# A kernel of three layers of work, two of them with experts: where the gathered spare steps stand in the expert loop

## What was changed

One line is different. It gives the sequence of steps in both expert loops, on all engines.

```diff
-ORDER = [s for j in range(SPARE) for s in (2 * j, 2 * j + 1, STATIC + j)]
+ORDER = [s for j in range(SPARE + 1) for s in ([2 * j, 2 * j + 1] if j < SPARE else []) + ([STATIC + j - 1] if j else [])]
```

## The computation

```python
def hier_moe(h, w_group, b_group, w_expert, b_expert, w1, w3, w2):
    ...
    combine = jnp.sum(jax.nn.one_hot(expert_id, MOE_EXPERTS, dtype=jnp.float32) * weights[..., None], axis=1)
    hid = jax.nn.silu(jnp.einsum('td,edf->tef', t, w1)) * jnp.einsum('td,edf->tef', t, w3)
    hid = hid * combine.astype(hid.dtype)[:, :, None]
    y = jnp.einsum('tef,efd->td', hid, w2)
```

## Where the time went without the edit

| what | before |
|---|---|
| median of three runs | 3377.06 us (3374.76 to 3378.51) |
| profiled execution | 3376.94 us, its span 3375.0 us |
| PE busy | 3218.1 us (95%), 13516 instructions |
| DVE busy | 1758.0 us (52%) |
| ACT busy | 883.8 us (26%) |
| chain that ended last | PE 63%, DVE 5%, DMA 2% |
| L941 (first product of a step) in that chain | 2% of the span |
| plain queue q1 | 348.01 MB, 32.6% of 16 engines |
| gathering queue q0 | 19.98 MB, 1.7% of 16 engines |
| transfer of one expert into the arena | 1536.0 KB, 44 of them |

### One profiled run, no edit

The page is one execution under the profiler, slowest core; times in us unless marked ns, Lnnn a source line. Parts: engine busy times, 40 slices in busy tenths (PEclk is TensorE's granted clock), DMA queues, the critical chain, the costliest instruction groups (busy, mean ns, idle before and its releaser), DMA issues.

```text
span 3375.0 us, 36879 instructions
## 1 busy us (share of the span) xinstructions
PE 3218.1 (95%) x13516; PEld 2059.5 (61%) x13516; DVE 1758.0 (52%) x3507; ACT 883.8 (26%) x1774; POOL 285.6 (8%) x246
## 2 busy tenths in 40 slices
PE   7988998999998998999999999999999999999998
PEld 4743653787744554565555555555554666878887
DVE  2254235787723336887444454444468854454554
ACT  2241221344321221154232131111111623222212
POOL 1200430243200430000000000000000000000000
PEclk9999998999999998999999999999999999999999
DMA  8646877533356874101111112222222111223231
GB/s 268 215 159 220 318 287 239 168 98 97 87 179 224 318 287 132 44 20 49 43 38 50 50 44 57 67 58 57 56 65 68 41 52 50 75 69 88 81 88 63
DMA packets 418495, 394.01 MB, mean 117 GB/s; under 512 B 27888, under 2 KB 353648, under 8 KB 410896
## 3 DMA queue, kind: packets, MB, share of 16 engines
q1 hardware_dynamic: 384768, 348.01, 32.6%
q10 hardware_dynamic: 15120, 23.68, 2.2%
q0 software_dynamic: 18432, 19.98, 1.7%
HBM read 440.78 MB, written 31.52 MB: 140 GB/s over the span
## 4 chain that ended last, share of the span: by engine, by line
PE 63%; DVE 5%; DMA 2%; ACT 1%; issue 1%; ACTq 0%; DVEq 0%; POOL 0%; POOLq 0%
PE psum L741 38%; PE psum L726 7%; PE psum L1231 3%; PE psum L941 2%; DMA ring<-in_w_branch 1%; PE psum L960 1%; PE psum L1387 1%; PE psum L1399 1%; PE psum L1314 1%; DVE arena L2163 1%; PE psum L1351 1%; PE psum L1341 1%; PE psum L926 1%; DVE arena L2160 1%; ACT scratch L1596 1%
## 5 line engine op out<-in xcount | busy, mean ns | idle before, releaser
L741 PE MATMUL psum<-arena,ring 128*128 128x384 f32 (+1 forms) x2592 | 747.2, 439 | 13.1 <-DVE psum L2160 6.2
L741 PEld LDWEIGHTS psum<-arena,ring 128*128 128x128 f32 x2592 | 491.9, 191 | 239.7 <-DVE psum L2160 13.3
L741 PE MATMUL psum<-hT,ring 128*128 128x384 f32 (+1 forms) x2176 | 621.6, 439 | 0.0
L741 PEld LDWEIGHTS psum<-hT,ring 128*128 128x128 f32 x2176 | 413.3, 190 | 187.1 <-issue 5.3
L1604 ACT ACTIVATE scratch<-psum 128x256 f32<-128x256 f32 (+1 forms) x408 | 175.0, 429 | 946.8 <-PE psum L741 814.0
L2160 DVE TENSOR_TENSOR ring<-ring 128x512 f32<-128x512 f32 (+1 forms) x336 | 215.9, 661 | 260.8 <-PE psum L741 249.2
L2160 DVE TENSOR_TENSOR psum<-psum,scratch 128x256 f32<-128x256 f32 (+1 forms) x328 | 155.7, 479 | 371.1 <-PE psum L741 270.2
L1604 ACT ACTIVATE arena<-psum 128x512 f32<-128x512 f32 (+5 forms) x417 | 196.2, 500 | 498.9 <-PE psum L726 164.8
L726 PE MATMUL psum<-hT,ring 128*128 128x512 f32 (+1 forms) x832 | 313.1, 537 | 9.7 <-DVE hT L2156 5.8
L1596 ACT ACTIVATE arena<-psum,cols 128x256 f32<-128x256 f32 (+3 forms) x280 | 131.8, 493 | 514.1 <-PE psum L941 191.5
L726 PEld LDWEIGHTS psum<-hT,ring 128*128 128x128 f32 x832 | 160.0, 193 | 161.7 <-issue 143.7
(11 more groups left out here) (265 smaller groups left out, 3609.5 us busy)
## 6 DMA issues: line engine op xcount, KB each, us to landing
ring<-in_w_in SPq DMA_DIRECT2D x172, 512.0 KB, 4.1
arena<-in_moe_w SPq DMA_DIRECT2D x44, 1536.0 KB
ring<-in_ada_w SPq DMA_DIRECT2D x96, 512.0 KB, 6.2
ring<-in_w_mod SPq DMA_DIRECT2D x48, 512.0 KB, 5.5
ring<-in_ssm_w_in SPq DMA_DIRECT2D x48, 512.0 KB, 5.4
ring<-in_w_branch SPq DMA_DIRECT2D x64, 256.0 KB, 3.2
hT<-in_moe_w SPq DMA_DIRECT2D x10, 1536.0 KB
ring<-in_moe_w SPq DMA_DIRECT2D x10, 1024.0 KB
```

What stands on the lines that cost most here:

```text
L741: mm = nc.tensor.matmul(flat(bank_, nb), lhs[:, k, :], rhs(k), start=(start and k == 0), stop=(k == kd_ - 1), skip_group_check=True)
```

## Expected

The prediction took TensorE and the weight transfers as level bounds in the expert loops. One more spare step, 6.45 us a loop, less some recovery gave 5.5 us a loop, 11 us in all: 3388 us, range 3382 to 3392.

## Measured

Change in run time: +0.52%.

| kernel | median us | lowest to highest, runs | ratio to before, 95% interval | loop 1, us | loop 2, us |
|---|---|---|---|---|---|
| before | 3376.47 | 3374.76 to 3378.51, 4 | | 158.14 | 158.95 |
| the change | 3395.41 | 3386.7 to 3398.68, 4 | 1.0052 (1.003 to 1.0073) | 165.92 | 168.11 |

The account below looks back on a forecast made before the run.

Parts of the forecast that it names:

- The direction: Whole kernel: slower by over 0.2%, chance 0.82; predicted 3388 us.
- the main mechanism: Expert loops: from step 5 fixed steps keep their times, two spare steps follow step 15; plus 6.45 us each loop.
- Some comes back: Each loop's end: 2.5 us between last weights and step 15, and small transfer holes, cut the loss to 5.5 us.
- The wait before step 3: Loop's front: step 3 due 6.45 us sooner, 3.15 MB need 7.4 us plus starting time; wait of 1 to 4 us.
- The way to the other side: Both loops: transfer holes close, weight waits of 4.26 and some 2 us vanish, giving 3371 us; no separate chance given.

## Afterwards

### Why the prediction was right or wrong

**The direction and the main mechanism held.** The prediction said that TensorE and the weight transfers are level in the expert loops, that from step 5 on no fixed step can start sooner when a spare step ahead of it is taken away, and that one more spare step of 6.45 us then follows the last fixed one. That is the main cause of the measured outcome: the weights come hardly sooner than before, TensorE waits for them where it had a spare step to do, and that step is done behind the last weights instead. Against the loop's first product, step 15 started at 144.25 and 146.54 us with the change and at 142.93 and 143.83 us before, although it stands one place earlier; behind it come two spare steps in place of one. The second spare step is 12.9 of the 16.9 us that the two loops gained. Counted on TensorE instead, the same 16.9 us are 10.8 us more of waiting for weights and 5.3 us of products at the lower clock behind the waits; some 0.8 us are in neither.

With only the first third of each weight loaded for experts 6 to 31, and the rest left out, the same new order took 3367.64 us, ratio 0.9978 (0.9966 to 0.9989) to the kernel before: without the weights' lateness the order costs nothing. With S0 left ahead of step 2 and only the later spare steps moved back, the loops took 166.94 and 166.60 us, as long as with the whole change (165.92 and 168.11); step 3 then hardly waited, and step 5 waited 6.66 and 5.01 us instead. With S0 alone moved, and one spare step at the end as before, they took 163.41 and 166.48 us, by the wait at step 3. Added up the two halves would be 29 us, and together they cost 16.9 us: they are one cost, paid wherever a fixed step loses the spare step ahead of it.

**The step that failed: "Some comes back".** The prediction took 1 us a loop off the 6.45 us, because the last weights landed 2.5 us before they were used, and because earlier requests could fill small holes in the transfers. Nothing came back: the fixed steps ended 1.32 and 2.71 us later than before. So the term was -1 us a loop and measured +1.3 and +2.7, and the whole came to 3395.41 us, above the range of 3382 to 3392 us that stood around 3388 us. The 2.5 us could not be spent, since they lay behind the last step that waited. In loop 1 step 15 starts 38.77 us behind step 11 in both kernels; in loop 2 it is 38.94 us before and 40.62 us with the change, the 1.7 us more being step 11's product at the lower clock (5.36 us in place of 3.67). To end sooner, step 11 would have had to start sooner, and it waits for weights in both kernels; it started 1.3 and 1.0 us later (0.36 of the latter from a slower first product of the loop). With fixed steps merely kept in their places the sum would have been 3376.5 and 12.9, 3389.4 us. Part of the distance to the median is scatter: four runs of the changed kernel lie from 3386.7 to 3398.68 us.

**Where the lateness comes from.** The wait before step 3 was sized at 1 to 4 us, by 3.15 MB at 424 GB/s; it measured 5.39 and 6.42 us. From the end of step 0 to the start of step 3 it took 12.85 us in loop 2 (1119.60 to 1132.45). The rate was wrong, since the transfers begin at 230 GB/s, and so were the bytes: 4.90 MB passed from 1119 to 1133, and not 3.15. The kernel before had shown it: its transfers too ran at 264 GB/s in the first 4 us, and its step 3 came 12.9 us behind step 0. That was just enough, for with S0 left in its place and only the later spare steps moved, step 3 waited 0.30 us in one loop and not in the other. The 424 GB/s were read from a stretch that begins 6 us behind the request. The Trainium skill, in "DMA: Bandwidth & Descriptors", section "Issuing engines are not separate DMA queues", says that transfers started by different engines run on the same 16 DMA engines and interleave. The trace agrees: GpSimd's 0.80 MB went by among the 4.10 MB of SyncE.

**Two followers of that wait were not foreseen.** The first is a hole where the prediction expected holes to be filled: step 2's second product stood behind the waiting product of step 3, so the next request came late, and the transfers ran at 159 GB/s for 6 us where they had 300 GB/s before. With step 2 finished ahead of the wait they ran at 405 GB/s, step 5 started 3.0 and 4.3 us sooner, and loop 2 took 160.15 us; but loop 1 took 168.39 us, so what the hole costs in the end is shown in one loop of two, and the median, 3387.27 us, is not clearly below 3395.41. The second is TensorE's clock: behind the wait the granted clock was 0.50, and the product of step 3 took 5.01 and 5.98 us in place of 3.67; behind step 11's wait in loop 2 it took 5.36 us. With TensorE kept busy through those waits by products that nobody reads, the clock stayed at 1.00 and the products of steps 3 and 11 took 3.67 us each; loop 2 took 162.85 us in place of 168.11, loop 1 165.40 in place of 165.92, and the median, 3392.4 us, can't be told from 3395.41. The Trainium skill, in "TensorE: Matmul & The Clock Gate", section "What's actually happening", says that an idle array is clocked at 1.2 GHz and a busy one at 2.4 GHz; the 0.50 and 1.00 of the trace are these two levels.

**The way to the other side,** that the waits of the kernel before would vanish, did not come about: in the profiled execution TensorE's waits for weights rose from 2.5 to 8.7 us in loop 1 and from 4.3 to 8.9 us in loop 2.

### What to carry to other kernels

Where a loop's compute and its transfers are level, steps that need little or no transfer are worth most in front of the step whose data comes last, and least behind the last load: each one put there is paid in full. When such a step is moved, write down for every load when it can be asked for and when it is needed, and take how long it took from the nearest case in the trace, with all that was in flight, and not its bytes over the best rate. Slack behind the last step that waits can't be spent: look for the slack ahead of it. And where an engine runs one step ahead, a wait in the early product also holds back whatever frees buffers behind it.

### What the runs showed of the hardware that was not expected

TensorE waited for weights for 3.74 us or more eight times in the loops of these kernels. Each time the granted clock fell to 0.50, during the wait or up to 1.1 us behind it, and 3 to 6 us of work passed before it was back at 1.00 (4.7 us in loop 2 of the changed kernel). Shorter ones went either way: it stayed at 1.00 after 2.55 us in the kernel before, and fell after 1.95 us in the changed kernel and after 2.59 us where step 2 was finished first. So a wait of 2 to 3 us can cost 1.7 us more than its length in one place (5.36 for 3.67 us) and nothing in another.

A gain at step 3 or 5 need not reach the loop's end. With the clock kept up, loop 1 had 1.3 us less of slow products and ended 0.5 us sooner, loop 2 had 4.0 us less and ended 5.3 us sooner. With step 2 finished ahead of the wait, step 5 started 3.0 and 4.3 us sooner, and yet loop 1 ended 2.5 us later and loop 2 8.0 us sooner. The two loops have the same number of steps and the same fixed bytes, with other tokens for each expert. That it depends on which load is in flight at that moment is a guess that no run shows.
